# The first stage of a decoder layer re-ordered: query jobs among the quarters, the copy of the transposed activations on two engines, gates and compression ahead of keys and values

### What is the reference?

```python
def reference(x, norm_w, w_in, conv_w, ..., w_proj_a, w_proj_b, w_out, final_norm_w):
    h = rmsnorm(x, norm_w[l])
    proj = h @ w_in[l]
    (h_a, b_a, c_a, z_a, q, k_c, v_c, k_s, v_s, k_w, v_w, g_nsa, z_b, g_mix) = jnp.split(proj, offsets, axis=-1)
    y_a = short_conv_mixer(h_a, b_a, c_a, z_a, conv_w[l], conv_b[l]) @ w_proj_a[l]
    # compressed keys/values (blocks of 32, stride 16, a two-layer MLP), 8 selected blocks of 64, a window of 512
    o_b = nsa_attention(q, k_c, v_c, k_s, v_s, k_w, v_w, sigmoid(g_nsa), pe_k, pe_v, w1_k, w2_k, w1_v, w2_v)
    y_b = (o_b * jax.nn.silu(z_b)) @ w_proj_b[l]
    g = jax.nn.sigmoid(g_mix)
    mixed = g[:, :, 0] * y_a + g[:, :, 1] * y_b
    x = x + mixed @ w_out[l]
    return rmsnorm(x, final_norm_w)
```

### Which lines change?

The job lists are cut anew: in the front, two `Q` jobs follow the `kc` jobs of each of the first three quarters, and the eight `K`, `V` jobs of the first head group go to the `c` steps of G = 0 and to the end of the compression (two of them there). The waits for keys and values are by quarter instead of all at once. Even tiles of `hT` are copied by ScalarE and odd ones by VectorE, with a semaphore each; ScalarE's squares run up to seven tiles ahead, and a first root on the identity stands ahead of them. Gates come before the compression. The host lays every weight out in blocks as they lie in SBUF, so that one transfer loads each (four for a block of keys and values before); the first three weight blocks wait for the first tile of `x`, and the loads of the compression's weights, of block 3 and of the first convolution weights follow the eighth normalized tile. The small constant loads change their order.

```diff
--- before.py
+++ after.py
...
@@ -84,9 +83,11 @@
                  "fimp": [128, 16, 32]}
-_IN_SHAPES = {"x": [T, D], "w_in": [D, N_IN], "nw_b": [128, D], "conv_wT": [128, 8, 3], "conv_bT": [128, 8],
-              "peT_k": [64, 64], "peT_v": [64, 64], "w1k": [2048, 128], "w1v": [2048, 128],
-              "w2k": [128, 64], "w2v": [128, 64], "wpa": [D, D], "wpb": [D, D], "wo": [D, D], "fnw_b": [128, D]}
+
+_IN_SHAPES = {"x": [T, D], "nw_b": [128, D], "conv_wT": [128, 8, 3], "conv_bT": [128, 8],
+              "w_att": [14, 128, 8, 256], "w_conv": [8, 4, 128, 8, 128], "w_tail": [4, 4, 128, 8, 256], "w_gn": [128, 8, 48],
+              "wo": [2, 128, 8, 512], "pe_k": [128, 16, 2], "pe_v": [128, 16, 2], "w1k": [128, 16, 128], "w1v": [128, 16, 128],
+              "w2k": [128, 64], "w2v": [128, 64], "fnw_b": [128, D]}
 NX = 10
@@ -94,8 +95,11 @@
 CONV_UNITS = [0, 2, 2, 3, 0, 2, 2, 3, 0, 2, 2, 3, 1, 3, 3, 4]
-O_CONV = {"h": O_HA, "c": O_C, "a": O_ZA, "b": O_B}
 CONV_KINDS = "hcab"
+
+WA_BLOCKS = ["KC", "VC", ("Q", 0), ("KV", 0), ("Z", 0)]
+for _g in range(1, NG):
+    WA_BLOCKS += [("KV", _g), ("Q", _g), ("Z", _g)]
 def _plan_steps():
@@ -141,10 +145,10 @@
 def _plan_jobs(segs):
-    by_seg = {-1: []}
-    by_seg[-1] += [("kc", p, tg) for tg in range(4) for p in range(4)]
-    by_seg[-1] += [("Q", tg, h) for tg in range(3) for h in range(2)]
-    by_seg[-1] += [(kind, 0, tg) for tg in range(4) for kind in "KV"]
+    by_seg = {-2: [], -1: [(kind, 0, tg) for tg in range(4) for kind in "KV"]}
+    for tg in range(4):
+        by_seg[-2] += [("kc", p, tg) for p in range(4)]
+        by_seg[-2] += [("Q", tg, h) for h in range(2)] if tg < 3 else []
     unit = 0
@@ -172,17 +176,14 @@
         given = [(total * (i + 1)) // len(steps) for i in range(len(steps))]
-        if seg >= 0:
-            quota += [g1 - g0 for g0, g1 in zip([0] + given, given)]
-        else:
-            quota += [0] * len(steps)
+        quota += [g1 - g0 for g0, g1 in zip([0] + given, given)]
         done = 0
         for pos, (kind, a, b) in enumerate(by_seg[seg]):
             done += _parts(kind)
-            at = -1 if seg < 0 else steps[[x >= done for x in given].index(True)].n
-            n_front = len(by_seg[-1])
+            at = -1 if seg == -2 else steps[[x >= done for x in given].index(True)].n
+            n_front = len(by_seg[-2])
             k = len(out)
-            slot = 2 + k % 4 if seg < 0 else 6 + (k - n_front) % 2
+            slot = 2 + k % 4 if seg == -2 else 6 + (k - n_front) % 2
             out.append(Job(k, seg, kind, a, b, count.get(kind, 0), at, slot))
...
@@ -387,7 +380,7 @@
         if tt >= 2:
-            tensor.wait_ge(s_hT, tt - 1)
+            tensor.wait_ge((s_hTe, s_hTo)[tt % 2], tt // 2)
         pv = psbf(tt % 2)
@@ -401,7 +394,7 @@
                     tensor.wait_ge(s_kco, 2 * jobs[pos - ring].i + 2)
-            elif j.seg == 0 and pos < 2:
+            elif j.seg > -2 and pos < 2:
                 tensor.wait_ge(s_gat, 2)
...
@@ -472,14 +465,17 @@
         for tg in range(4):
-            tensor.wait_ge(s_hT, 4 * tg + 4)
+            tensor.wait_ge(s_hTe, 2 * tg + 2)
+            tensor.wait_ge(s_hTo, 2 * tg + 2)
             for q in range(4):
                 for _ in range(8):
                     next(dense)
                 if tg < 3:
                     pe_transpose_x(4 * tg + 4 + q)
-        for _ in dense:
-            pass
+            if tg < 3:
+
+                for _ in range(16):
+                    next(dense)
     def pe_gates():
@@ -489,14 +485,13 @@
             mm.then_inc(s_gn, 1)
-    def pe_compress():
-        tensor.wait_ge(l_cw1, 16 * 8)
+    def pe_compress(dense):
+        pe_gates()
+        tensor.wait_ge(l_cw1, 16 * 6)
         tensor.wait_ge(s_kce, 32)
         tensor.wait_ge(s_kco, 32)
         tensor.wait_ge(s_q, 12)
-        tensor.wait_ge(s_k, 8)
-        tensor.wait_ge(s_v, 4)
         for which, (w1, pe_) in enumerate(((w1k, pek), (w1v, pev))):
@@ -519,8 +514,12 @@
                 second(e - 1)
-        pe_gates()
+
+        for _ in range(8):
+            next(dense)
         second(7)
+        for _ in range(8):
+            next(dense)
     def pe_scores(s):
...
@@ -576,16 +575,15 @@
         tensor.wait_ge(l_q[0], 16 * 2)
-        dense = pe_dense(DENSE, 2)
         for s in STEPS:
             if s.G < 15 and s.kind == "w" and s.first and s.hl == 0:
                 tensor.wait_ge(l_q[(s.G + 1) % 4], 16 * 2 * ((s.G + 1) // 4 + 1))
                 tensor.wait_ge(s_q, 4 * (s.G + 2))
-            if s.kind == "w" and s.first and s.hl == 0 and s.tg == 0:
-                tensor.wait_ge(s_k, 8 * (s.g + 1))
-                tensor.wait_ge(s_v, 4 * (s.g + 1))
+            if s.kind == "w" and s.first and s.hl == 0:
+                tensor.wait_ge(s_k, 8 * s.g + 2 * s.tg + 2)
+                tensor.wait_ge(s_v, 4 * s.g + s.tg + 1)
             pe_scores(s)
-            for _ in range(QUOTA[s.n]):
+            for _ in range(QUOTA[s.n] - (16 if s.n == 0 else 0)):
                 next(dense)
@@ -654,9 +652,7 @@
         scalar.wait_ge(s_xT, tt + 1)
-        scalar.copy(hT[:, :, tt * 128:(tt + 1) * 128], psbf(tt % 2).rearrange("p (k t) -> p k t", k=8)).then_inc(s_hT, 1)
-        if tt + 3 < 16:
-            act_square(tt + 3)
+        scalar.copy(hT[:, :, tt * 128:(tt + 1) * 128], psbf(0).rearrange("p (k t) -> p k t", k=8)).then_inc(s_hTe, 1)
     def act_job(j):
@@ -684,17 +680,30 @@
     def act_front():
-        for tt in range(3):
+
+        scalar.wait_ge(l_id, 16)
+        scalar.activation(stat[:, 111:112], ident[:, 0:1], AF.Sqrt)
+        for tt in range(4):
             act_square(tt)
-        for tt in range(4):
-            act_hT(tt)
+            if tt == 2:
+                act_hT(0)
+        act_square(4)
+        act_hT(2)
+        act_square(5)
+        act_square(6)
+        at = 0
         for tg in range(4):
             for q in range(4):
-                act_job(FRONT[4 * tg + q])
-                if tg < 3:
+                act_job(FRONT[at])
+                at += 1
+                if tg < 3 and q % 2 == 0:
                     act_hT(4 * tg + 4 + q)
-        for j in FRONT[16:]:
-            act_job(j)
+                if 4 * tg + q + 7 < 16:
+                    act_square(4 * tg + q + 7)
+            if tg < 3:
+                act_job(FRONT[at])
+                act_job(FRONT[at + 1])
+                at += 2
     def act_gates():
@@ -703,6 +712,7 @@
     def act_compress():
+        act_gates()
         for which in range(2):
@@ -712,7 +722,6 @@
             scalar.activation(hids[e % 2][:, 0:NCMP], PS[e % 2][:, 0:NCMP], AF.Silu, bias=stat[:, 48 + e % 2:49 + e % 2]).then_inc(s_hid, 1)
-        act_gates()
     def act_attention():
@@ -831,19 +840,27 @@
         vector.tensor_copy(obs[G % 2][:, :, :], psbf(slot).rearrange("p (j t) -> p j t", j=2)).then_inc(s_oT, 1)
+    def dve_hT(tt):
+        vector.wait_ge(s_xT, tt + 1)
+        vector.tensor_copy(hT[:, :, tt * 128:(tt + 1) * 128], psbf(1).rearrange("p (k t) -> p k t", k=8)).then_inc(s_hTo, 1)
+
     def dve_front():
         vector.wait_ge(l_nw, 16)
-        dve_xn(0)
-        dve_xn(1)
-        for tt in range(4):
-            dve_xn(tt + 2)
+        for tt in range(6):
+            dve_xn(tt)
+            if tt in (2, 4):
+                dve_hT(tt - 1)
+        at = 0
         for tg in range(4):
             for q in range(4):
-                dve_job(FRONT[4 * tg + q])
-                if tg < 3 and 4 * tg + q + 6 < 16:
+                dve_job(FRONT[at])
+                at += 1
+                if 4 * tg + q + 6 < 16:
                     dve_xn(4 * tg + q + 6)
-        for j in FRONT[16:]:
-            dve_job(j)
+                if tg < 3 and q % 2:
+                    dve_hT(4 * tg + 4 + q)
+            if tg < 3:
+                at += 2
     def dve_compress():
@@ -976,54 +993,37 @@
     def load_wa(i):
-        name = wa_blocks[i]
         if i >= 4:
             gpsimd.wait_ge(s_job, wa_last_job(i - 4).k + 1)
-        if name in ("KC", "VC"):
-            off = O_KC if name == "KC" else O_VC
-            gpsimd.dma_start(out=wa[i % 4][:, :, :], in_=wv["w_in"][:, :, off:off + 256]).then_inc(l_wa[i % 4], 16)
-        elif name[0] == "KV":
-            for q, off in enumerate((O_KS, O_KW, O_VS, O_VW)):
-                off += 64 * name[1]
-                gpsimd.dma_start(out=wa[i % 4][:, :, 64 * q:64 * q + 64], in_=wv["w_in"][:, :, off:off + 64]).then_inc(l_wa[i % 4], 16)
-        else:
-            off = (O_Q if name[0] == "Q" else O_ZB) + 256 * name[1]
-            gpsimd.dma_start(out=wa[i % 4][:, :, :], in_=wv["w_in"][:, :, off:off + 256]).then_inc(l_wa[i % 4], 16)
+        gpsimd.dma_start(out=wa[i % 4][:, :, :], in_=dr["w_att"][i]).then_inc(l_wa[i % 4], 16)
     def load_conv(ct):
         for i, kind in enumerate(CONV_KINDS):
             s = 4 * (ct % 2) + i
             if ct >= 2:
                 gpsimd.wait_ge(s_job, JOB[kind, ct - 2, 3].k + 1)
```

(108 more changed lines are left out.)

### Where does the old version spend its time?

The page is one execution under the profiler, slowest core; times in us unless marked ns, Lnnn a source line. Parts: engine busy times, 40 slices in busy tenths (PEclk is TensorE's granted clock), DMA queues, the critical chain, the costliest instruction groups (busy, mean ns, idle before and its releaser), DMA issues.

```text
span 1213.3 us, 28263 instructions; the slowest of 8 cores (1209.6 to 1213.3 us)
## 1 busy us (share of the span) xinstructions
PE 1106.0 (91%) x9695; PEld 647.5 (53%) x9864; DVE 555.0 (46%) x1196; ACT 746.5 (62%) x1336; POOL 320.8 (26%) x349
## 2 busy tenths in 40 slices
PE   2698999999899999999899998989999899999995
PEld 1346665665665665566556554655554344444442
DVE  3533644544455454455453546555442233433344
ACT  4753677888776888777788865778771113333432
POOL 4211143151360612174414046260407000000000
PEclk9899999999999999999999999999999999999997
DMA  9985500006220300460040009221019941241224
GB/s 235 185 85 54 58 8 20 14 14 61 38 33 25 41 20 6 50 74 9 20 49 12 11 19 135 37 34 30 10 60 203 187 99 35 70 131 43 70 70 156
DMA packets 117782, 76.18 MB, mean 63 GB/s; under 512 B 63117, under 2 KB 110989, under 8 KB 117645
## 3 DMA queue, kind: packets, MB, share of 16 engines
q0 software_dynamic: 88656, 27.42, 23.4%
q1 hardware_dynamic: 28989, 46.95, 13.0%
HBM read 84.98 MB, written 16.78 MB: 84 GB/s over the span
## 4 chain that ended last, share of the span: by engine, by line
PE 75%; issue 7%; ACT 6%; DVE 5%; DMA 4%; POOL 2%; SPq 1%; DVEq 0%; ACTq 0%; POOLq 0%
PE psb L464 17%; PE psb L629 14%; PE psb L540 12%; PE psb L566 7%; PE psb L417 7%; PE psb L438 5%; PE psb L603 4%; DMA s_wt<-wpb 3%; PE psb L426 2%; PE psb L543 2%; PE psb L530 1%; ACT s_Pb L727 1%; ACT s_Q L672 1%; DMA s_xt<-x 1%; PE psb L560 1%
## 5 line engine op out<-in xcount | busy, mean ns | idle before, releaser
L727 ACT ACTIVATE s_Pb<-psb 128x512 bf16<-128x512 f32 (+1 forms) x864 | 489.8, 579 | 176.6 <-PE psb L543 104.2
L464 PE MATMUL psb<-s_hT,s_wc 128*128 128x512 bf16 x969 | 296.4, 380 | 19.4 <-ACT s_Q L672 4.6
L566 PEld LDWEIGHTS psb<-s_V,s_Pb 128*128 128x128 bf16 x3296 | 209.5, 98 | 147.9 <-issue 5.2
L566 PE MATMUL psb<-s_V,s_Pb 128*128 128x65 bf16 x3296 | 241.4, 193 | 11.2 <-ACT s_Pb L727 3.3
L540 PE MATMUL psb<-s_Q,s_KS 128*128 128x512 bf16 (+3 forms) x584 | 194.2, 344 | 0.0
L1036 POOL TENSOR_TENSOR s_prod<-s_O_st,s_coef 128x768 f32<-128x768 f32 x64 | 96.3, 1504 | 343.4 <-DVE s_coef L901 343.4
L417 PE MATMUL psb<-s_hT,s_wa 128*128 128x512 bf16 x480 | 138.5, 393 | 20.3 <-ACT s_hT L657 15.3
L464 PEld LDWEIGHTS psb<-s_hT,s_wc 128*128 128x128 bf16 x1024 | 92.1, 98 | 72.3 <-issue 26.4
L629 PE MATMUL psb<-s_hT,s_wt 128*128 128x512 bf16 x499 | 121.1, 383 | 5.0 <-DVE s_O_st L890 2.2
L890 DVE COPY s_O_st<-psb 128x260 f32<-128x260 f32 x128 | 54.6, 427 | 150.1 <-PE psb L566 149.9
L540 PE MATMUL psb<-s_Q,s_KW 96*128 96x512 bf16 x448 | 118.8, 302 | 2.5 <-DVE s_V L798 2.5
(11 more groups left out here) (124 smaller groups left out, 1482.8 us busy)
## 6 DMA issues: line engine op xcount, KB each, us to landing
s_xt<-x SPq DMA_DIRECT2D x16, 512.0 KB, 17.9
s_wc<-w_in POOLq DMA_DIRECT2D x32, 256.0 KB, 7.1
s_xr<-x SPq DMA_DIRECT2D x16, 512.0 KB, 5.3
out<-s_os SPq DMA_DIRECT2D x16, 512.0 KB, 3.8
s_wa<-w_in POOLq DMA_DIRECT2D x10, 512.0 KB, 6.4
scr_a<-s_oas SPq DMA_DIRECT2D x32, 128.0 KB, 1.8
scr_b<-s_obs SPq DMA_DIRECT2D x16, 256.0 KB, 2.1
s_wt<-w_in POOLq DMA_DIRECT2D x8, 512.0 KB, 21.5
```

The source lines that it names most:

```text
L464: mm = tensor.matmul(bank[:, :], wc[s][:, k, :], hT[:, k, tcols(j.b)], start=(k == 0), stop=(k == 7))
L566: mm = tensor.matmul(acc[:, i * 65:(i + 1) * 65], P[:, at:at + 128], V2s[s.g % 2][:, p.kt, vb, :], start=(s.first and p.off == 0 and i == ...
L727: scalar.activation(P[:, 0:s.width], bank[:, 0:s.width], AF.Exp).then_inc(s_exp, 1)
```

### What were the times without the change?

| | |
|---|---|
| time, median of 3 | 1219.45 us (1219.24 to 1325.89) |
| profiled execution: time; span of its slowest core | 1214.32 us; 1213.3 us |
| TensorE (PE) busy | 1106.0 us (91%) |
| ScalarE (ACT) busy | 746.5 us (62%) |
| VectorE (DVE) busy | 555.0 us (46%) |
| GpSimd (POOL) busy | 320.8 us (26%) |
| software queue q0 | 88656 packets, 27.42 MB, 23.4% of 16 engines' span |
| hardware queue q1 | 28989 packets, 46.95 MB, 13.0% |

### What happened to the run time?

The kernel needs nearly the same time, 0.42% less.

The changed kernel took 1213.78 us in the median, the kernel before beside it 1218.05 us: a ratio of 0.9958, 95% interval 0.9941 to 0.9976. The gain is clear of the noise, but it is 0.4%, some 4 to 5 us, not the 19 us forecast. A few executions ran 3 to 9% longer at a lower granted clock on some of the cores; the medians count them, the ratios do not.

The account below looks back on a forecast made before the run. TensorE was taken to bound the kernel, with ScalarE setting the pace in the first 121 us. Gains of 11 to 15, 4 to 5 and 1 to 2 us sum to 16 to 22, say 19: 1200 us, between 1191 and 1211.

Parts of the forecast that it names:

- the quarters: Front: query jobs moved into TensorE's waits and half the hT copies on VectorE win 11 to 15 us.
- keys and values fill the latencies of the c steps: Compression and four c steps: the eight key and value jobs fill latencies there, winning another 4 to 5 us.
- the forecast's two terms: Front: 11 to 15 us up to the last kc job, and another 4 to 5 us from key and value jobs.
- The forecast's rival: Front: quarters grow by what query jobs saved, key and value evictions delay VectorE's c chain; about 1222 us; slower 0.04.
- weights in whole blocks win 1 to 2 us in the tail: Tail: moving weights in whole blocks shortens transfers, which TensorE barely waits for; 1 to 2 us.
- TensorE's order carries the front's gain to the end: After the front: TensorE's order carries a gain at the front to the end; no separate size.
- a stage that the forecast put at nothing: Attention stage: the forecast said nothing changes there.

### Why was the prediction wrong?

The main cause, outright: rid of two side effects the change wins 23 us, and as it was made it keeps 4 of them; the forecast counted both places as gains. Weight loads in whole blocks hold up another load at the start of the tail, and VectorE's program order makes TensorE wait in the four compressed-attention steps. With the tail's weight loads held back until that other load had landed the kernel took 1205.3 us, with VectorE's order altered 1206.7 us, with both 1195.6 us, where the change as made took 1213.8 and the kernel before 1218 us. In ratios to the kernel before: 0.9902, 0.9903, 0.9807 and 0.9958.

**Right: the quarters.** The forecast said that query jobs between the quarters and half of the `hT` copies on VectorE win 11 to 15 us by the last of those jobs. On one core they ended at 76.3 instead of some 88.4 us: 12.1 us. Nearly all of it, 11.4 us, is the query jobs' time after the last quarter; the last job of the quarters ended at 76.3 instead of some 77.1 us, so the quarters became hardly shorter. VectorE makes the copy in 0.68 us where ScalarE takes 1.01.

**Wrong: keys and values fill the latencies of the c steps, another 4 to 5 us.** They cost 2.5 us there instead (the 12.1 us had become 9.6 on the same core when the scores with the selected keys began: at 126.5 instead of 136.1). The step took the jobs for free work in gaps and did not follow the buffers, two PSUM banks (TensorE's output memory), emptied by VectorE, whose order put the previous steps' values ahead of the copies, while TensorE put the next jobs ahead of those values. TensorE waited 6.5 us in three places, and the granted clock between 100 and 120 us was 0.83 of full speed on that core, so that a key job of 1.89 us took 3.28. The lower clock was no new loss: in the 20 us around its own compressed-attention steps, 112 to 132, the kernel before had 0.83 on seven of the eight cores. With VectorE's copies moved ahead of the chain the waits were 0.7 us, the clock stayed at 1.00 from 100 to 120 us on that core, and the same scores began 8.9 us earlier in the mean over the cores: a lead of 18.5 us on the kernel before, where the change as made had 9.7 and the forecast's two terms add up to 15 to 20. So the jobs do fit into the gaps; the order of the copies was what the step lacked. The forecast's rival had named key and value evictions on VectorE, but as a delay of the c chain, and gave it 4%.

**Wrong: weights in whole blocks win 1 to 2 us in the tail.** On the slowest core the tail lost 9.4 us: 12.9 us ahead at the last values, 3.5 at the end. TensorE waited 11.7 us (1.4 before) for the first load of the convolution branch's result, 1 MB, which the core's own nine weight blocks, issued 2.5 us later, held up. The step looked only at who waited for weights, and not at which loads run beside them; the waits for weights themselves, 0.9 to 2.4 us before on seven of the eight cores, did go. In packets: in 50 us around the start of the tail, the weights' queue moved 3.50 MB in 6933 packets before (505 bytes each, on core 0) and 4.27 MB in 1168 after (3.7 KB each, on core 5). On core 5 the other queue moved 1.47 MB in the 4 us before these weights came and 0.31 MB in 5 us beside them.

The Trainium skill, "DMA: Bandwidth & Descriptors", section "Queues, rings and completion order", says that a DMA engine takes turns between its queues packet by packet. The traces agree, with what the profile counts as a packet: beside each other the two queues moved 161 and 160 packets in 5 us on core 5, and 334 and 322 before on core 0. With packets seven times as large each turn of the weights' queue took 0.40 us of an engine instead of 0.07. With the tail's weights read in rows again (packets of 504 bytes) the longest wait for the load was 4.2 us and the time 1206.9 us.

**Wrong: TensorE's order carries the front's gain to the end.** It did so on one core of each pair only. Over the changed kernel's 18 executions the pairs 0-1, 2-3, 4-5, 6-7 ended 10.6 us apart in the median, the earlier core at 1196.5 and the later at 1207.2; of the kernel before, in 12 executions, 3.5 us apart (2.0 in the 6 beside the run with both edits). The time is that of the slowest of eight, so a loss that hits half of the cores counts in full: the mean span fell by 11.4 us, the slowest by 4.0. With the weight loads held back the pairs were 4.6 us apart, with the altered order alone 8.7, with both 3.0.

**What stays open.** Why one core of each pair gets that load late enough for the weights to meet it. In the two profiles with long waits it was, in all eight pairs, the core whose last values came later by its own clock. On core 5 the load ahead of it in the same queue, 1 MB too, already took 7.4 us, on core 4 5.7. The Trainium skill, "HBM Reference", section "Specifications (TRN2)", says that the two cores of a pair share the bandwidth of one memory. The pairing of the spans agrees with it, but no run here shows that the partner's traffic is the reason. Nor is it shown why the waits are longer with the rest of the change beside the tail's blocks: blocks for the tail's weights in the kernel before gave waits of at most 3.9 us, and a time that did not change (ratio 1.0007, 0.9997 to 1.0016), with the earlier core of a pair 3 us faster in the median and the later one hardly (0.8 us). Between the first scores with the selected keys and the last values the lead grew from 9.7 to 12.7 us in the mean, in a stage that the forecast put at nothing; which wait that took away was not tried.

### What carries over to other kernels?

Before filling a latency with other work, write down each engine's program order for the two or three steps around it and follow each buffer once round: work that fills a gap on one engine must be drained on another before that one starts waiting for the first. Before making a transfer more efficient, list what else is in flight beside it: here larger packets of the bulk loads took the engines' time from the load that the next matmul waited for. Hold the bulk back until that one has landed, if it isn't needed at once. And look at the spans of all cores: a mean that falls by 11 us beside a slowest core that falls by 4 points to a loss that hits some cores and not others, although all run one program.

### What was not expected of the hardware?

While TensorE waited for the late load, its granted clock fell to a share of 0.50, which is 1.2 GHz, the lower of its two levels; these are windows of core 5 in the changed kernel (stretch, length, busy us and instructions of PE, PEld, DVE, ACT, POOL, then granted clock, DMA share, GB/s):

```profile
902.00:904.00 2.00, 0.00 (x0) 0.00 (x0) 0.00 (x0) 0.59 (x1) 1.80 (x2) 1.00 1.04 167
904.00:906.00 2.00, 0.00 (x0) 0.00 (x0) 0.00 (x0) 0.00 (x0) 1.59 (x4) 0.52 1.06 174
906.00:908.00 2.00, 0.00 (x0) 0.00 (x0) 0.00 (x0) 0.00 (x0) 1.80 (x3) 0.50 1.05 198
```

The first eight matmuls behind the wait took 3.57 us and the next eight 2.92, instead of 1.89: this wait cost 1.68 + 1.03 = 2.7 us more than it lasted.

The eight cores run the same program on the same amount of data, yet the changed kernel's ended 15.7 us apart, in fixed pairs, with either core of a pair the later one from execution to execution.
